# Moving three work regions of a decoder layer to the front of SBUF

## The edit

The regions w1, w2 and w3 (16, 32 and 48 KiB) are given out directly behind act1. The 23,680 bytes of block buffers and small tiles that lay between act1 and w1 come behind w3, in a new order. w_raw, w_hi, w_lo, x_T and act1 keep their places, and no instruction changes but in its addresses.

```diff
     act1 = place("act1", [P, DT, 2, T], F32R)
-    block_region = region(4)
-    right = place("right", [P, 2, 2, T], where=block_region)
-    rowbuf = place("rowbuf", [P, 2, 512], where=block_region)
-    ev = place("ev", [P, 2, 2, T])
-    squares_region = region(4)
-    group_sq = place("group_sq", [P, 4, T], where=squares_region)
-    squares = place("squares", [P, 2, 512], where=squares_region)
-    post_parts = place("post_parts", [P, 2, 4])
-    pre_parts = place("pre_parts", [P, 2, 4])
-    ple_parts = place("ple_parts", [P, 2, 4])
-    post_rs = place("post_rs", [P, 2])
-    pre_rs = place("pre_rs", [P, 2])
-    ple_rs = place("ple_rs", [P, 2])
-    scrap = place("scrap", [P, 1])
-    rs = place("rs", [P, T])
-    rg = place("rg", [P, T])
-    consts = place("consts", [P, CONSTS])
-    ident = place("ident", [P, P])
-    ones = place("ones", [P, P])
-    pT = place("p_T", [P, 2, T])
-    p_act = place("p_act", [P, 2, 2, T], F32R)
-    dt_raw = place("dt_raw", [SSM_HEADS, T])
-    head_consts = place("head_consts", [SSM_HEADS, 2])
 
     w1 = region(16)
     merged = place("merged", [P, DT, T], where=w1)
...
     bias_row = place("bias_row", [HEADS, CAUSAL], where=w3 + 1024)
+
+    block_region = region(4)
+    right = place("right", [P, 2, 2, T], where=block_region)
+    rowbuf = place("rowbuf", [P, 2, 512], where=block_region)
+    ev = place("ev", [P, 2, 2, T])
+    squares_region = region(4)
+    group_sq = place("group_sq", [P, 4, T], where=squares_region)
+    squares = place("squares", [P, 2, 512], where=squares_region)
+    pT = place("p_T", [P, 2, T])
+    p_act = place("p_act", [P, 2, 2, T], F32R)
+    rg = place("rg", [P, T])
+    dt_raw = place("dt_raw", [SSM_HEADS, T])
+    rs = place("rs", [P, T])
+    ident = place("ident", [P, P])
+    ones = place("ones", [P, P])
+    consts = place("consts", [P, CONSTS])
+    head_consts = place("head_consts", [SSM_HEADS, 2])
+    post_parts = place("post_parts", [P, 2, 4])
+    pre_parts = place("pre_parts", [P, 2, 4])
+    ple_parts = place("ple_parts", [P, 2, 4])
+    post_rs = place("post_rs", [P, 2])
+    pre_rs = place("pre_rs", [P, 2])
+    ple_rs = place("ple_rs", [P, 2])
+    scrap = place("scrap", [P, 1])
```

## The computation

```python
h = rms_norm(x, g_mix_pre)
proj = h @ w_in                       # 2048 x 17440: attention, SSM, short conv, three gates
merged = g_a * (y_attn @ w_br_attn) + g_m * (y_ssm @ w_br_ssm) + g_c * (y_sc @ w_br_conv)
x = x + rms_norm(merged @ w_out, g_mix_post)
u = square(relu(rms_norm(x, g_mlp_pre) @ w_mlp_up))      # 2048 x 8192
x = x + rms_norm(u @ w_mlp_down, g_mlp_post)             # 8192 x 2048
gate = sigmoid(rms_norm(x, g_ple_pre) @ w_ple_gate)      # 2048 x 2048
x = x + rms_norm(gate * (p @ w_ple_proj), g_ple_post)
```

## The kernel as it stood

| | |
|---|---|
| median of 3 runs | 1949.52 us (1947.95 to 1949.54) |
| the profiled execution's own time, its span | 1951.69 us, 1950.1 us |
| PE busy | 1906.9 us, 98%, 10166 matmuls |
| PE weight loads busy | 1625.7 us, 83% |
| VectorE, ScalarE busy | 1205.9 us (62%), 947.4 us (49%) |
| chain that ended last | PE 94%, DVE 2%, ACT 2% |
| granted TensorE clock, mean | 0.996 of full speed |

### One profiled run, no edit

One profiled execution on the slowest core, in us unless ns is written; L12 is line 12 of the kernel. 1 busy time (PEld: TensorE's weight loads), 2 busy tenths in 40 slices (PEclk: granted clock), 3 DMA queues, 4 the chain that ended last, 5 costly groups with the idle time before them and its releaser, 6 DMA issues.

```text
span 1950.1 us, 28941 instructions
## 1 busy us (share of the span) xinstructions
PE 1906.9 (98%) x10166; PEld 1625.7 (83%) x10166; DVE 1205.9 (62%) x1405; ACT 947.4 (49%) x1125; POOL 74.3 (4%) x113
## 2 busy tenths in 40 slices
PE   6999999999999999999999999999999999999997
PEld 5888888888888888888888888888888888888785
DVE  7445555666666788876555576556555654565674
ACT  5445555555445555565445464334434443444463
POOL 1010000000000101110000000100000000000010
PEclk9999999999999999999999999999999999999998
DMA  6575555665555655545556566655655555556553
GB/s 213 193 237 173 172 172 173 204 207 191 182 185 183 195 184 173 182 162 184 186 197 210 173 190 214 200 184 181 195 186 183 196 189 189 188 172 195 172 186 126
DMA packets 99798, 364.51 MB, mean 187 GB/s; under 512 B 11400, under 2 KB 11544, under 8 KB 99320
## 3 DMA queue, kind: packets, MB, share of 16 engines
q1 hardware_dynamic: 96624, 351.32, 55.1%
q0 software_dynamic: 2960, 12.36, 1.8%
q10 hardware_dynamic: 160, 0.12, 0.0%
HBM read 361.60 MB, written 3.70 MB: 187 GB/s over the span
## 4 chain that ended last, share of the span: by engine, by line
PE 94%; DVE 2%; ACT 2%; issue 1%; POOL 1%; DMA 0%; DVEq 0%; SPq 0%; ACTq 0%; POOLq 0%
PE ps L1373 43%; PE ps L1375 22%; PE ps L1391 9%; PE ps L1393 9%; PE ps L1392 9%; DVE w_lo L653 0%; ACT w_hi L307 0%; PE ps L1518 0%; DMA x_T<-x_in 0%; POOL group_sq L1324 0%; POOL group_sq L1321 0%; ACT group_sq L457 0%; DVE x_tok L1238 0%; PE ps L1520 0%; PE ps L1434 0%
## 5 line engine op out<-in xcount | busy, mean ns | idle before, releaser
L1373 PE MATMUL ps<-act,w_hi 128*128 128x512 f32 x3472 | 1232.0, 399 | 7.0 <-DVE act L683 5.9
L653 DVE TENSOR_TENSOR w_lo<-w_raw,w_hi 128x1024 fp32r<-128x1024 f32 x662 | 818.5, 1246 | 534.0 <-ACT w_hi L307 530.4
L307 ACT ACTIVATE w_hi<-w_raw 128x1024 fp32r<-128x1024 f32 x662 | 692.4, 1056 | 607.1 <-PE ps L1375 340.2
L1375 PE MATMUL ps<-act,w_lo 128*128 128x256 f32 x3472 | 976.3, 281 | 0.0
L1373 PEld LDWEIGHTS ps<-act,w_hi 128*128 128x128 f32 x3472 | 653.5, 188 | 165.8 <-DVE act L683 6.6
L1375 PEld LDWEIGHTS ps<-act,w_lo 128*128 128x128 f32 x3472 | 657.4, 189 | 0.2
L1391 PE MATMUL ps<-w_hi,act 128*128 128x512 f32 x768 | 302.8, 394 | 1.6 <-DVE act L1083 1.6
L1393 PE MATMUL ps<-w_hi,act 128*128 128x512 f32 x768 | 302.4, 394 | 0.0
L1392 PE MATMUL ps<-w_lo,act 128*128 128x512 f32 x768 | 302.3, 394 | 0.0
L1391 PEld LDWEIGHTS ps<-w_hi,act 128*128 128x128 f32 x768 | 144.6, 188 | 35.4 <-issue 1.7
L1393 PEld LDWEIGHTS ps<-w_hi,act 128*128 128x128 f32 x768 | 144.6, 188 | 33.3
(11 more groups left out here) (208 smaller groups left out, 826.3 us busy)
## 6 DMA issues: line engine op xcount, KB each, us to landing
w_raw<-w_stream SPq DMA_DIRECT2D x662, 512.0 KB, 3.5
a_rows<-decay_rows POOLq DMA_DIRECT2D x8, 512.0 KB, 6.8
x_T<-x_in SPq DMA_DIRECT2D x4, 512.0 KB, 6.1
x_tok<-x_tok_in POOLq DMA_DIRECT2D x4, 512.0 KB, 5.3
out<-x_tok SPq DMA_DIRECT2D x3, 512.0 KB, 2.8
bias<-bias_rows POOLq DMA_DIRECT2D x8, 128.0 KB, 3.9
gain_mix<-gains_in POOLq DMA_DIRECT2D x1, 1024.0 KB, 7.8
gain_mlp<-gains_in POOLq DMA_DIRECT2D x1, 1024.0 KB, 6.7
```

What stands on the lines that cost most here:

```text
L307: act.activation(whi[:, s, :], raw[:, s, :], ACT.Copy).then_inc(hi_ready, 1)
L653: dve.tensor_tensor(wlo[:, s, :], raw[:, s, :], whi[:, s, :], ALU.subtract)\
L1373: pe.matmul(out_, whi[:, s, at_:at_ + P], a.rearrange("p a t -> p (a t)"), start=first and i == 0, stop=False)
L1375: mm = pe.matmul(out_[:, T:2 * T], wlo[:, s, at_:at_ + P], a[:, 0, :], start=False, stop=last and i == len(kts) - 1)
```

## Forecast, written ahead of the run

TensorE, busy 98% of the span, was taken to bound the kernel; 1,920 matmuls at 4 to 5.2 ns each save 7.7 to 10.0 us, so 1,949.5 less about 9 gives 1,940.5 us, range 1,937 to 1,950.5.

## Measured

The kernel now needs 0.72% less time.

The changed kernel takes 1935.92 us (median of 8 runs) against 1949.53 us for the kernel before (median of 8): 13.6 us less; the ratio is 0.9928 with a 95% interval of 0.9913 to 0.9942. One run of the eight took 4877.70 us and is left out of the ratio; the other seven have a median of 1934.24 us and spread from 1929.94 to 1940.22 us, wider than the 1947.76 to 1951.24 us of the kernel before. The profiled execution took 1937.6 us, with a span of 1936.0 us against 1950.1 us before.

The account below looks back on a forecast made before the run.

Parts of the forecast that it names:

- TensorE bounds the kernel: Whole kernel: TensorE is busy 98% of the span, and the weight stream, ScalarE and VectorE keep up beside it.
- The pace depends on where the tile lies: Row-wise products: 60 us hold 260 matmuls with act3 or act2 stationary, 266 with act1, so address may set pace.
- nearness: Row-wise products: distance, not alignment, makes act1 faster; time stays at 1,949.5 us; chance 0.32 for within 0.2%.
- The alignment was taken against act1: Regions lie whole KiB behind act1 afterwards, so act2 and act3 get its alignment; before, 23,680 bytes lay between.
- The sum: Output and down projections: 1,920 matmuls at 4 to 5.2 ns each save 7.7 to 10.0 us, giving 1,940.5 us.
- the cost of one matmul: Output and down projections: each matmul on the path that sets the end gains 4 to 5.2 ns.
- The 4 ns: Row-wise products: one matmul's record takes 393 ns against 389 ns.
- the 5.2 ns: Row-wise products, from matmuls held in 60 us: 230.8 ns each with act3 or act2 against 225.6 with act1.
- the stages where activations move: Activations as moving operand: y_att and act1 differ by 2 ns with y_att ahead, so nothing was counted.
- the two branch products that the prediction looked at: Gated products with y_att and y_sc, 256 pairs: counted at nothing; in the slower case, 2 ns more each.

## Looking back

### Why the prediction named the right cause and sized it too small

The main cause: in the row-wise products (the stages in which activations are TensorE's stationary operand and weights move past them), the activation tiles of the output projection and the down projections lay 128 bytes off a multiple of 256 bytes from the weight tiles, and this cost 5.6 ns per matmul on average. The change put them on the multiple, and the 1,920 matmuls of these projections went from 232.4 to 226.7 ns each (232.38 to 226.74 before rounding), 10.8 us of the 14.1 us between the two profiled spans. With 128 bytes of padding ahead of the three regions the changed kernel fell back to 1948.11 us; with four 32-byte tiles moved in the kernel before, and nothing else, it took 1934.44 us.

Point by point:

- TensorE bounds the kernel, and only addresses change: right. PE is busy 98% of both spans, and a full 60 us of 60 in the stretches compared.
- The pace depends on where the tile lies, and alignment rather than nearness makes the last gate, whose stationary tile is act1, faster: right. The prediction read this from the trace before, where 60 us held 266 matmuls in the last gate and 260 in the output projection. With 128 bytes left empty ahead of the regions, nearness kept, the output projection went back from 267 to 260.
- The alignment was taken against act1: this is true of the bytes, but act1 is not the partner. With the weight tiles alone 128 bytes out of step with all activation tiles, the last gate fell to 260 matmuls in 60 us as well, and the kernel took 1951.56 us.
- The sum was the step that failed, in two of its terms; the measured median of 1935.92 us lies below its lower end of 1,937. First, the cost of one matmul was taken too small: 4 to 5.2 ns, 7.7 to 10.0 us in all, where the starts over whole stages give 5.6 ns and 10.8 us. The 4 ns came from the median of single records, whose ends are modelled; the 5.2 ns from whole counts in 60 us, where one matmul more or less is 0.9 ns and records that only reach into the window are counted too. The starts were to be had in the trace before. With 10.8 us the sum would have come to 1,938.7 us, still inside the range.
- Second, the stages where activations move (the block stages: weights stationary, activations moving) were put at nothing, because single records of two tiles differed by only 2 ns. In the two branch products that the prediction looked at, the profiled pair shows no gain: 270.5 us before and 271.4 us after. All block stages together, however, took 3.0 us less, 1361.1 against 1364.1 us, and this took the time below the range. Why they did stays open: they changed pace between kernels in which the distances between tiles were the same.
- Also left out were the four embedding units (48 matmuls), whose stationary tile p_act was 96 bytes off: 0.3 us.

The Trainium skill, page "SBUF — State Buffer", section "Who interferes with whom", gives TensorE two independent read ports, one for the moving operand and one for weight loads, and has TensorE wait on nobody. The Trainium skill, page "TensorE: Matmul & The Clock Gate", section "Step-by-step: what each phase is for", says likewise that loading the next weights takes no read bandwidth from the running matmul. By that alone an offset between the two tiles should cost nothing. The trace differs: 232.4 against 226.7 ns at the same granted clock of 1.00, with nothing changed but addresses, so the measurement decides.

The runs show that the two tiles' offset counts. ScalarE, VectorE and the transfers work on the same weight slots meanwhile, but the trace before speaks against their having a part in it. In its second and third down projections, 52 matmuls ran from start to next start with no instruction of ScalarE, VectorE or GpSimd in the trace and took 232.2 ns on average; 78 ran with no transfer packet under way and took 232.4 ns, as did all matmuls there. That TensorE's two reads meet in the memory is what is left as the likeliest reading; no run shows the meeting itself.

### What to carry to other kernels

Where float32 (fp32r) activation tiles are stationary and weight tiles move past them back to back, place both kinds at offsets that differ by a multiple of 256 bytes; here 2.4% of such a stage hung on it. Small tiles of odd size placed behind the large ones cannot shift them. Before changing anything, compare stages of the same shape: how many matmuls a fully busy stretch holds shows a few nanoseconds per matmul that busy shares of 98% hide. Take the pace from starts over a whole stage rather than from the records' durations.

### What the runs showed of the hardware that was not expected

The cost has a period of 256 bytes: with the activation tile of the down projections moved by 256 bytes against the weight tiles and that of the output projection by 512, their matmuls still took 226.7 ns. Within the period it has no simple order: at offsets of 64, 96, 128 and 224 bytes the row-wise matmuls took 233.3, 234.6, 232.6 and 233.3 ns in an embedding unit (12 matmuls, one unit read for each), against 226.7 ns at 0. A common shift did not matter: with every tile 128 bytes further on, the kernel took 1934.09 us.

In the block stages (weights stationary, activations moving), two paces occur at one and the same placement. In the kernel before, the same loop over the same tiles took 90.44 us in the second quarter of the up projections and 88.75 us in the third (353.3 and 346.7 ns per pair of matmuls), and the two branch stages with y_att and y_sc took 271.4 us in the changed kernel but 266.2 us with only the four 32-byte tiles moved or with everything shifted by 128 bytes. All block stages together took 1361.1, 1358.8, 1356.8 and 1363.1 us in the four kernels in which the activation tiles of the output and down projections are in step with both weight tiles, w_hi and w_lo. Placement may have a part in it, too: the second to fourth quarters of the up projections took 90.44 us each in these four kernels, 89.87 us each with the weight tiles 128 bytes out of step with all activation tiles, and 89.60 us each with w_lo alone out of step, where all block stages took 1354.2 us, the least of all kernels. So these runs do not show that alignment is without effect where activations move, nor which way it would go. Which pace a stage falls into was not settled; the spread of the changed kernel's runs, 1929.94 to 1940.22 us, is of the same size, but only one of them has a trace.
